# mLSTM decay matrix: from a broadcast of maxima and a biased exponential to selector matmuls and a mask

### What is the reference?

```python
bcum = jnp.cumsum(fc, axis=-1)
dmat = bcum[..., :, None] - bcum[..., None, :] + ic[..., None, :]
dmat = jnp.where(causal, dmat, -jnp.inf)
inter = bcum + m[..., None]
m_t = jnp.maximum(inter, jnp.max(dmat, axis=-1))
w_inter = jnp.exp(inter - m_t)
s = jnp.einsum('bhtd,bhsd->bhts', qc, kc) * jnp.exp(dmat - m_t[..., None])
num = (w_inter[..., None] * jnp.einsum('bhtd,bhde->bhte', qc, c_s)
       + jnp.einsum('bhts,bhse->bhte', s, vc))
den = w_inter * jnp.einsum('bhtd,bhd->bht', qc, n_s) + jnp.sum(s, axis=-1)
h_out = num / jnp.maximum(jnp.abs(den), jnp.exp(-m_t))[..., None]
```

### Which lines change?

The broadcast of M, its round trip through memory, the subtraction on GpSimd and the bias are gone. TensorE makes a(s) - M(t) for each head in PSUM banks 0 and 1, which the scores use afterwards: one float32 matmul of the chunk's columns of R with a selector of row 32 + h (SELA), and one of a selector of row 64 + h, with -1 (SELM), with the same columns of R. VectorE clips at zero and adds the causal mask, into WT (`mask`), and ScalarE takes one exponential of all 8 heads in place. The new pieces run at s = 0; the exponential was at s = 1. The scores now wait for the mask. GpSimd makes the two selectors once.

```diff
-    MBC = r2d.take("MBC", [P, 2, H, P])
+    SELA = r2d.take("SELA", [P, H, P])
+    SELM = r2d.take("SELM", [P, H, P])
...
-                def maxima(t):
-                    if t >= 2:
-                        sp.wait_ge(s_WT, t - 1)
-                    sp.dma_start(MBC[:, t % 2], dM[:, tok(t)].partition_broadcast(P)).then_inc(s_mx[t % 2], 16)
-
...
-                        if s == -4:
-                            sp.wait_ge(s_R, 1)
-                            sp.dma_start(dM, R[64:64 + H]).then_inc(s_dM, 16)
-                            sp.wait_ge(s_dM, 16)
-                            sp.wait_ge(s_out, OUT_OF["g", 1] + 1)
-                            maxima(0)
-                            maxima(1)
...
+                pool.wait_ge(s_out, OUT_OF["g", 1] + 1)
+                pool.memset(SELA[:], 0.0)
+                link(pool.memset(SELM[:], 0.0))
+                pool.affine_select(out=SELA[:], in_=SELA[:], compare_op=ALU.not_equal, fill=1.0,
+                                   base=-32, pattern=[[-1, H], [0, P]], channel_multiplier=1)
+                pool.affine_select(out=SELM[:], in_=SELM[:], compare_op=ALU.not_equal, fill=-1.0,
+                                   base=-64, pattern=[[-1, H], [0, P]], channel_multiplier=1).then_inc(s_sel, 1)
...
-                def exponents(t):
-                    pool.wait_ge(s_mx[t % 2], 16 * (t // 2 + 1))
-                    pool.tensor_tensor(MBC[:, t % 2], bc(causalT[:].unsqueeze(1), [P, H, P]), MBC[:, t % 2], ALU.subtract).then_inc(s_Dm, 1)
 
...
+                    if s == 0 and t < TT:
+                        act.wait_ge(s_Dm, t + 1)
+                        act.activation(WT[:], WT[:], ACT.Exp).then_inc(s_WT, 1)
...
-                    if s == 1 and t < TT:
-                        act.wait_ge(s_Dm, t + 1)
-                        if t >= 1:
-                            act.wait_ge(s_PT, t)
-                        for h in range(H):
-                            last = act.activation(WT[:, h], MBC[:, t % 2, h], ACT.Exp, bias=TR[:, t, 32 + h:32 + h + 1])
-                        last.then_inc(s_WT, 1)
...
+                def mask(t):
+                    dve.wait_ge(s_D, t + 1)
+                    if t >= 1:
+                        dve.wait_ge(s_PT, t)
+                    for g in range(2):
+                        last = dve.scalar_tensor_tensor(out=WT[:, 4 * g:4 * g + 4], in0=ps[g][:].rearrange("p (h c) -> p h c", h=4), scalar=0.0,
+                                                        in1=bc(causalT[:].unsqueeze(1), [P, 4, P]), op0=ALU.min, op1=ALU.add)
+                    last.then_inc(s_Dm, 1)
+
...
+                        if s == 0:
+                            mask(t)
...
+                def decays(t):
+                    if t == 0:
+                        pe.wait_ge(s_e, 2)
+                        pe.wait_ge(s_sel, 2)
+                    else:
+                        pe.wait_ge(s_PT, t)
+                    for h in range(H):
+                        o = ps[h // 4][:, (h % 4) * P:(h % 4 + 1) * P]
+                        pe.matmul(o, R[:, tok(t)], SELA[:, h], start=True, stop=False)
+                        last = pe.matmul(o, SELM[:, h], R[:, tok(t)], start=False, stop=True)
+                    last.then_inc(s_D, 1)
+
                 def keys(t):
                     if t == 0:
-                        pe.wait_ge(s_e, 2)
                         pe.wait_ge(s_exin, 1)
...
                 def scores(t):
-                    if t >= 1:
-                        pe.wait_ge(s_PT, t)
+                    pe.wait_ge(s_Dm, t + 1)
...
+                        if s == 0:
+                            decays(t)
```

More of the change, by code:

```diff
@@ L163, in layer_kernel @@
     dV, dMV, dMO = dram("dV", [S, CH]), dram("dMV", [S, CH]), dram("dMO", [S, CH])
-    dM = dram("dM", [H, S])
     dX1, dH2 = dram("dX1", [S, D]), dram("dH2", [S, D])
@@ L287, in stage12 @@
         s_mb, s_exin, s_ex = s2("mb"), s2("exin"), s2("ex")
-        s_dM, s_mx = s2("max_out"), [s2("max0"), s2("max1")]
-        s_S, s_int, s_Dm, s_WT, s_PT = s2("S"), s2("inter"), s2("Dmasked"), s2("WT"), s2("PT")
+        s_D, s_S, s_int, s_Dm, s_WT, s_PT = s2("D"), s2("S"), s2("inter"), s2("Dmasked"), s2("WT"), s2("PT")
         s_tmp, s_kw, s_intra, s_num, s_upd, s_C = s2("tmp"), s2("kw"), s2("intra"), s2("num"), s2("upd"), s2("C")
@@ L349, in piece @@
                             values(t + 1)
-                        if s == 2 and 1 <= t < TT - 1:
-                            maxima(t + 1)
                         if s == 4:
@@ L476, in piece @@
                     if t is None:
-                        if s == -2:
-                            exponents(0)
                         return
-                    if s == 5 and t + 1 < TT:
-                        exponents(t + 1)
                     if s == 1 and t < TT:
```

### What does the profiler show before the change?

How to read it: one execution, slowest core, us unless ns; L and a number is a source line. 1 busy time by engine, 2 the same in 40 slices (tenths; PEclk the granted TensorE clock), 3 DMA queues, 4 the chain that set the end, 5 groups by cost and what they waited for, 6 DMA issues and landing times. The chain is left out here.

```text
span 2397.6 us, 37508 instructions
## 1 busy us (share of the span) xinstructions
PE 2188.6 (91%) x11707; PEld 1911.0 (80%) x11708; DVE 1640.8 (68%) x2004; ACT 1309.9 (55%) x1791; POOL 501.3 (21%) x586
## 2 busy tenths in 40 slices
PE   7999996989798599999999999999999999999950
PEld 5887775888687598987999899898777898798940
DVE  4545644644534677788777977878888778878748
ACT  4253324434422466667666766666676766767640
POOL 2016742211200111212111211111122111211114
PEclk9999995666898699999999999999999999999975
DMA  4233324223335478899877987979999979989768
GB/s 158 83 101 102 101 66 98 53 64 122 108 114 184 154 258 276 284 341 357 293 252 256 344 290 260 324 242 296 360 357 363 313 239 332 359 287 332 255 223 357
DMA packets 458990, 561.00 MB, mean 234 GB/s; under 512 B 61709, under 2 KB 349454, under 8 KB 458934
## 3 DMA queue, kind: packets, MB, share of 16 engines
q1 hardware_dynamic: 446933, 517.55, 65.9%
q0 software_dynamic: 12000, 42.74, 5.0%
HBM read 506.91 MB, written 53.25 MB: 234 GB/s over the span
## 5 line engine op out<-in xcount | busy, mean ns | idle before, releaser
L1355 DVE TENSOR_TENSOR VL<-RAW,VH 128x2048 fp32r<-128x2048 f32 x389 | 886.1, 2286 | 147.9 <-ACT VH L1350 147.8
L1350 ACT ACTIVATE VH<-RAW 128x2048 fp32r<-128x2048 f32 x390 | 725.8, 1907 | 88.3 <-DMA RAW<-in_expert_w_gate_up 52.9
L2087 PE MATMUL banks<-T,VH 128*128 128x384 f32 x1920 | 549.4, 360 | 8.0 <-ACT yb L1880 5.7
L2089 PE MATMUL banks<-T,VL 128*128 128x192 f32 x1680 | 421.9, 251 | 0.0
L2087 PEld LDWEIGHTS banks<-T,VH 128*128 128x128 f32 x1920 | 354.5, 189 | 11.4 <-DVE VL L1355 7.4
L2089 PEld LDWEIGHTS banks<-T,VL 128*128 128x128 f32 x1680 | 322.2, 192 | 0.3
L196 PE MATMUL banks<-VH,A 128*128 128x512 f32 x512 | 209.0, 408 | 7.2 <-DVE A L1926 7.2
L198 PE MATMUL banks<-VH,T 128*128 128x512 f32 x544 | 212.2, 390 | 0.0
L197 PE MATMUL banks<-VL,T 128*128 128x512 f32 x544 | 212.2, 390 | 0.0
L196 PE MATMUL banks<-VH,T 128*128 128x512 f32 x544 | 211.9, 390 | 0.0
L198 PE MATMUL banks<-VH,A 128*128 128x512 f32 x512 | 200.5, 392 | 0.0
(11 more groups left out here) (337 smaller groups left out, 3981.5 us busy)
## 6 DMA issues: line engine op xcount, KB each, us to landing
RAW<-in_expert_w_gate_up SPq DMA_DIRECT2D x264, 1024.0 KB, 7.7
RAW<-in_expert_w_down SPq DMA_DIRECT2D x130, 1024.0 KB, 9.6
RW<-in_w_in SPq DMA_DIRECT2D x24, 512.0 KB, 5.6
dY<-zeros SPq DMA_DIRECT2D x17, 512.0 KB, 5.6
dY<-yb SPq DMA_DIRECT2D x68, 128.0 KB, 8.9
dY<-yb SPq DMA_DIRECT2D x32, 256.0 KB, 9.7
xin<-in_x SPq DMA_DIRECT2D x8, 512.0 KB, 12.0
MBC<-dM SPq DMA_DIRECT2D x8, 512.0 KB, 9.7
```

The costliest lines, as they stand in the source:

```text
L1350: act.activation(VH[:, i, ks], RAW[:, i, ks], ACT.Copy).then_inc(s_hi, 1)
L1355: dve.tensor_tensor(VL[:, i, ks], RAW[:, i, ks], VH[:, i, ks].bitcast(f32), ALU.subtract).then_inc(s_w, 1)
L2087: last = pe.matmul(o[:, 0:2 * NW], VH[:, c % 3, k, col], T2[:, k], start=k == 0, stop=k == KT - 1)
L2089: pe.matmul(o[:, HI_ALL], VL[:, c % 3, k, col], T2[:, k, HI_ALL], start=False, stop=False)
```

### How fast was the old version?

| | |
|---|---|
| median of 3 runs | 2391.23 us (2377.0 to 2399.31) |
| profiled execution | 2399.31 us, its span 2397.6 us |
| TensorE matmul busy | 2188.6 us (91%) |
| VectorE, ScalarE, GpSimd busy | 1640.8, 1309.9, 501.3 us |
| granted TensorE clock, mean | 0.924 |

### What was expected?

The prediction took TensorE to bound the stretch the change touches, with relief of other engines almost wholly off the path. It added 256 x 0.125 = 32 us to 2391 us, giving 2423 us, range 2402 to 2440.

### What happened to the run time?

New time over old: 1.0076, so slower.

The changed kernel takes 2402.73 us (median of 17 runs, 2389.82 to 2422.43), the kernel before 2384.11 us (median of 17 runs, 2370.8 to 2399.31). The ratio is 1.0076, with a 95% interval of 1.0056 to 1.0094: slower by 18.6 us, or by 13 to 22 us. The two profiled executions have equal spans (2397.6 us before, 2397.3 us after), because the profiled execution of the kernel before was its slowest one: its attention stage took 273.5 us where that of the changed kernel took 251.6 us, and behind it both took 1760.9 us. The difference of the spans says nothing, and the stages have to be read one by one.

The account below looks back on a forecast made before the run.

Parts of the forecast that it names:

- TensorE bounds the stage and the relief of the other engines is worth almost nothing: From 190 to 240 us TensorE is busy 50.00 of 50 us; removed ScalarE (19.6 us) and GpSimd (19.1 us) work is almost all off the path.
- VectorE's idle half: From 190 to 240 us VectorE is busy 25.54 of 50 us, so the 16 new masks of 512 columns fit.
- A float32 matmul runs as two instructions, 256 in all: On TensorE, 16 new float32 matmuls a chunk, 128 in all, run as two instructions each, making 256.
- 0.112 to 0.16 us an instruction, likeliest 0.125, so 32 us: Price of TensorE's new 128-column matmuls, estimated from 0.112 us at 65 columns and 0.26 at 260: 32 us added, between 29 and 41.
- Few of them are absorbed in waits: Few of the 32 us added on TensorE hide in its waits, since the stage ends with TensorE's last group.
- a limit on the way to a faster kernel: Rival: new matmuls cost nothing and all 7.0 us of TensorE's projection idle time goes, giving 2384 us; faster by over 1%: 0.03.
- The base: Time of the whole kernel before the change, taken as 2391 us, to which 32 us were added.

### Why the prediction missed

The main cause of the slowdown is TensorE's time for the 128 new float32 matmuls, in a stage that TensorE bounds. Added alone to the kernel before, with every old instruction in place, they moved the end of the first stage from 363.2 to 385.7 us and the time by a ratio of 1.0089; the change itself moved it to 384.8 us, ratio 1.0076. With the new matmuls taken out of the changed kernel the stage ended at 364.8 us.

Step by step:

- *TensorE bounds the stage and the relief of the other engines is worth almost nothing.* Right in its sum. With the matmuls in place, all the rest of the change (11.1 us less of ScalarE by 19.6 - 8.5, 19.1 us less of GpSimd, no broadcasts) moved the end of the stage by 1.0 us to the good, and without them by 1.6 us to the bad. But this is a balance of two terms, of which the prediction named one. In the changed kernel without its new matmuls the relief took TensorE's listed waits from 6.7 to 2.7 us, and 5.3 us of new waits came: ScalarE copies the keys behind an exponential that waits for VectorE's mask. The masks were said to fit in VectorE's idle half, and what the chain through them would hold up was put at nothing. With the matmuls in place the chain costs 1.4 us of waits.
- *A float32 matmul runs as two instructions, 256 in all.* Right: the trace shows x128 for each of the two calls of 64. The FP8 and Floating Point Precision page of the Trainium skill, section TensorE Precision Notes, counts four passes through the array for true FP32; the trace agrees in proportion at 128 columns, with 0.223 us in float32 (1.74 ns a column) against 0.227 us for 512 columns in the single-instruction products of the projection (0.44 ns a column). At 260 columns it agrees too (two instructions of 0.22 us, 1.7 ns a column), at 65 it does not (two of 0.112 us, 3.4 ns a column).
- *0.112 to 0.16 us an instruction, likeliest 0.125, so 32 us.* Too high. It is 0.111 us from start to start, and 28.7 us in all with the transitions. The estimate went between 0.112 us at 65 columns, a distance from start to start, and 0.26 us at 260 columns, which is busy time divided by the count and holds the latency behind the last instruction of each four; from start to start it is 0.22 us. From 65 to 128 columns the distance did not grow at all, and from 128 to 260 it doubled, so the lower bound was the value. This error is worth 3.3 us.
- *Few of them are absorbed in waits.* This is the step that failed most for its size: about 7.1 of the 28.7 us were. The prediction took TensorE's idle time in the stage to be 7.0 us in all. That was the idle time of one group of projection matmuls, and 2.7 us of it are still there in the changed kernel. Between 100 and 400 us the first stage of the kernel before has 6.7 us of listed waits: 4.3 us for the split of a weight block on VectorE, 1.8 us for `num` and 0.6 us of issue. They had been read as a limit on the way to a faster kernel, and not as room for the new work, although one of the eight new pieces stands right ahead of the longest, of 3.2 us. The changed kernel has 1.4 us of listed waits there, which explains 5.3 us. Most of the other 1.8 us is no wait: behind the wait of 3.2 us the kernel before ran eight matmul distances at 0.43 instead of 0.227 us, at a granted clock of 0.50, which is 1.6 us, and the changed kernel kept 1.00 there. (In a second trace of the kernel before the clock stayed at 1.00, and two more waits of 0.5 us stood in place of the slow stretch.) 3.7 of the 7.1 us lie at this one boundary. This is shown by moving the same added matmuls by one piece in the kernel before: the wait and the slow stretch came back, and the stage ended at 389.5 instead of 385.7 us, in one trace each, where two traces of the kernel before agree within 0.7 us.
- *The base.* 2391 us was the median of three runs; that of 17 is 2384 us. The absolute forecast of 2423 us was 7 us too high for this alone. From 2384 us, +28.7 - 7.1 gives 2406 us, where 2403 was measured.

The price (3.3 us too much) and what was absorbed (7.1 us not taken off) add up to the difference between the 32 us that were expected and the 21.6 us in the stage; in the time it was 18.6 us (13 to 22).

### What carries over to other kernels?

Work moved onto the engine that bounds a stage costs its distance from start to start there, whatever it takes off others, less what it puts in the place of a wait. So look up, for each place where the new work will stand, which wait ends right behind it. Here a piece of 3.6 us right ahead of a late operand was free, in the place of a wait of 3.2 us and a slow stretch behind it, and the same piece one place later in the program was not. Price short matmuls by the distance of their starts in the timeline, not by their durations or busy time. Look also at what stands in line behind an instruction that gets a new wait, as the copy of the keys did here. And where a stage behind varies from run to run, compare the ends of the stage that was changed.

### What did the runs show of the hardware?

**The attention stage varies with the clock.** Its code is the same in all of these kernels, and the trace has the same 1256 matmuls in it. From `cneg`, its first instruction on ScalarE, to the next stage's first XT activation it took 273.54 and 262.30 us in two traces of the kernel before, 251.62 us in the changed one, and 251.30, 269.10 and 250.75 us with the matmuls added, moved and repeated. Busy times of VectorE (141.5 to 142.7 us) and ScalarE (114.3 to 115.1 us) hardly differ; TensorE's granted clock does. The windows from `cneg` to that activation of the kernel before, first and second trace:

```profile
363.21:636.75 273.54, 233.56 (x1256) 217.62 (x1256) 142.72 (x234) 115.10 (x265) 62.78 (x75) 0.65 0.27 74
```

```profile
363.86:626.16 262.30, 221.72 (x1256) 205.76 (x1256) 142.14 (x234) 114.91 (x266) 62.79 (x75) 0.69 0.28 77
```

and of the changed kernel:

```profile
384.76:636.38 251.62, 209.93 (x1256) 194.77 (x1256) 142.02 (x234) 114.43 (x266) 62.78 (x75) 0.72 0.29 80
```

With one of the two matmuls of each head it took 258.8 us at 0.70, and with none 251.1 us at 0.73.

In the first pair of traces the stage gave back all that the change had cost, which the 17 runs of each do not bear out. Both traces of the kernel before are of executions slower than its median (2399.3 and 2387.7 us, medians 2384.1 and 2378.4), so its usual attention stage may well be shorter than in either; no trace shows that. Whether the change has a small part in it (18.6 us in the medians against 21.6 us in the stage) is within the interval and stays open. It wasn't found why the clock falls less in one execution than in another.

**The clock fell behind a single wait, but not each time.** At the weight block of chunk 4 the kernel before stood still for 3.2 us in both its traces. In the first the granted clock was then 0.50 from 247 to 249 us, in the second it stayed at 1.00. With the added matmuls one piece later it was 0.50 again, from 262 to 264 us, behind a wait of 3.20 us. Why it fell in one and not in the other stays open.

**VectorE and GpSimd hold each other up.** VectorE's split of a weight block takes 1.22 us an instruction at the median; at that boundary the first two took 4.91 us together in the kernel before. One by one (VectorE's timeline):

```profile
242.31 2.69 DVE L631 TENSOR_TENSOR WL<-RW,WH 128x1024 fp32r<-128x1024 f32 x1
```

```profile
244.93 2.29 DVE L631 TENSOR_TENSOR WL<-RW,WH 128x1024 fp32r<-128x1024 f32 x1
```

The first ran from 242.31 to 245.00 us, and TensorE was released at 245.15 us. GpSimd's subtraction ran from 241.57 to 243.93, so the split ended 1.07 us after it. GpSimd's next instruction, issued at 243.88, took 2.26 us where its median is 1.29, and ended at 246.14 us, 1.14 us after the first split. The second split, begun at 244.93, ended at 247.22 us, 1.08 us after GpSimd. So each stood still until the other had finished, rather than running slower beside it. Without the subtraction the pair took 3.43 us (the changed kernel) and 3.45 us (without its matmuls), the first split 1.22 us of it, and with the subtraction and the added matmuls 4.93 us. The SBUF — State Buffer page of the Trainium skill, section SBUF: two separate sides, has VectorE instructions with two SBUF inputs and GpSimd take turns at a shared pair of ports, held for a whole instruction; the trace agrees. Here it was worth 1.6 us of TensorE's wait at this boundary (3.21 us before, 1.63 us in the changed kernel without its matmuls). With the added matmuls in that place it was worth little: two waits of 0.9 us together with the subtraction, and none in the changed kernel, which has no subtraction.
